# Feed-forward down projections: outputs of groups 0 to 9 staged by ScalarE and added onto x in HBM by accumulating DMAs

**Profile.** One profiled execution on the slowest core, in us unless ns is written; L12 is line 12 of the kernel. 1 busy time (PEld: TensorE's weight loads), 2 busy tenths in 40 slices (PEclk: granted clock), 3 DMA queues, 4 the chain that ended last, 5 costly groups with the idle time before them and its releaser, 6 DMA issues.

```text
span 2515.4 us, 41773 instructions
## 1 busy us (share of the span) xinstructions
PE 2483.0 (99%) x16340; PEld 2425.8 (96%) x16340; DVE 1724.6 (69%) x2796; ACT 1060.5 (42%) x1836; POOL 849.0 (34%) x527
## 2 busy tenths in 40 slices
PE   8999999999999999999999999999999999999998
PEld 7999999999999999998999999899999999999998
DVE  8877497666666666786655665649766666666678
ACT  5755253333333333334444444615433333333333
POOL 2001324334444333443333333023334344333341
PEclk9999999999999999999999999999999999999999
DMA  4112311111111111133233332411111111111112
GB/s 145 49 45 67 105 33 51 51 51 51 51 51 47 47 47 44 46 145 121 91 100 96 100 103 88 156 59 34 51 51 51 51 51 47 46 48 45 43 51 94
DMA packets 102770, 170.17 MB, mean 68 GB/s; under 512 B 11909, under 2 KB 50309, under 8 KB 102318
## 3 DMA queue, kind: packets, MB, share of 16 engines
q1 hardware_dynamic: 96622, 145.19, 17.9%
q10 hardware_dynamic: 5952, 22.30, 2.4%
HBM read 145.93 MB, written 26.23 MB: 68 GB/s over the span
## 4 chain that ended last, share of the span: by engine, by line
PE 78%; DVE 6%; ACT 1%; issue 1%; DVEq 0%; ACTq 0%
PE psum L1369 19%; PE psum L1225 12%; PE psum L1227 12%; PE psum L1226 12%; PE psum L1431 4%; PE psum L1435 3%; PE psum L1433 3%; PE psum L1465 2%; PE psum L1111 2%; PE psum L1489 2%; PE psum L1477 1%; PE psum L1668 1%; DVE line L2377 1%; DVE inverse_rms L2389 1%; DVE line L2337 0%
## 5 line engine op out<-in xcount | busy, mean ns | idle before, releaser
L742 POOL TENSOR_TENSOR w_lo<-w_raw,w_hi 128x512 fp32r<-128x512 f32 x232 | 371.3, 1602 | 780.9 <-ACT w_hi L1793 780.3
L1225 PE MATMUL psum<-xn_hi,w_hi 128*128 128x352 f32 x1568 | 506.0, 323 | 4.5 <-DVE w_lo L742 3.8
L1227 PE MATMUL psum<-xn_lo,w_hi 128*128 128x352 f32 x1568 | 505.8, 323 | 0.0
L1226 PE MATMUL psum<-xn_hi,w_lo 128*128 128x352 f32 x1568 | 504.6, 322 | 0.0
L1793 ACT ACTIVATE w_hi<-w_raw 128x512 fp32r<-128x512 f32 x294 | 184.1, 629 | 535.6 <-DVE w_raw L2623 317.3
L1369 PE MATMUL psum<-h_hi,w_hi 128*128 128x352 f32 x1032 | 332.4, 322 | 1.0 <-DVE x L2714 0.9
L1369 PE MATMUL psum<-h_hi,w_lo 128*128 128x352 f32 x1032 | 333.1, 323 | 0.0
L1369 PE MATMUL psum<-h_lo,w_hi 128*128 128x352 f32 x1032 | 332.4, 322 | 0.0
L1225 PEld LDWEIGHTS psum<-xn_hi,w_hi 128*128 128x128 f32 x1568 | 294.4, 188 | 6.7 <-DVE w_lo L742 2.8
L1227 PEld LDWEIGHTS psum<-xn_lo,w_hi 128*128 128x128 f32 x1568 | 295.9, 189 | 0.0
L1226 PEld LDWEIGHTS psum<-xn_hi,w_lo 128*128 128x128 f32 x1568 | 294.8, 188 | 0.0
(11 more groups left out here) (362 smaller groups left out, 5533.7 us busy)
## 6 DMA issues: line engine op xcount, KB each, us to landing
w_raw<-in_w SPq DMA_DIRECT2D x190, 256.0 KB, 2.8
w_raw<-in_w SPq DMA_DIRECT2D x56, 512.0 KB, 3.6
w_raw_third<-in_w SPq DMA_DIRECT2D x98, 256.0 KB, 2.9
k_pages<-in_cache_k SPq DMA_DIRECT2D x128, 64.0 KB, 2.0
v_pages<-in_cache_v SPq DMA_DIRECT2D x128, 64.0 KB, 2.0
scratch_line<-scratch_row ACTq DMA_DIRECT2D x1, 4608.0 KB, 20.8
x<-in_x SPq DMA_DIRECT2D x8, 528.0 KB, 8.5
scratch_x<-x ACTq DMA_DIRECT2D x1, 4224.0 KB, 13.5
```

The lines of the kernel that those rows point to most:

```text
L742: return eng.tensor_tensor(out_lo, op_src(op), out_hi.bitcast(F32), ALU.subtract).then_inc(FS[l][LOW[op][0]], 1)
L1225: pe.matmul(out, op_hi(op)[:, k, :], hi, start=start, stop=False, skip_group_check=True)
L1226: pe.matmul(out, op_lo(op)[:, k, :], hi, start=False, stop=False, skip_group_check=True)
L1227: return pe.matmul(out, op_hi(op)[:, k, :], lo, start=False, stop=True, skip_group_check=True)
```

**Timings so far.**

| what | value |
|---|---|
| time, median of 3 runs | 2516.66 us (2516.47 to 2517.02) |
| span of the profiled execution | 2515.4 us |
| PE busy | 2483.0 us, 99% |
| DVE busy | 1724.6 us, 69% |
| ACT busy | 1060.5 us, 42% |
| POOL busy | 849.0 us, 34% |
| DVE additions to x, L2714 | 176 of 1251 ns, 220.1 us |
| PE idle before the down matmuls L1369, released by these additions | 0.9 us |
| DMA | 170.17 MB, mean 68 GB/s |

**Task.**

```python
def conv_ffn(x, buf, w_up, conv_w, conv_b, w_down):
    u = x @ w_up
    u_full = jnp.concatenate([buf.astype(u.dtype), u], axis=1)
    uc = causal_dwconv(u_full, conv_w, conv_b)
    new_buf = u_full[:, -(FFN_CONV_W - 1):]
    val, gate = uc[..., :D_FF], uc[..., D_FF:]
    return (jax.nn.gelu(gate) * val) @ w_down, new_buf
...
        x = x + y
        y, fbuf = conv_ffn(rmsnorm(x, p['norm_ffn'][l]), ffn_buf0[l], p['ffn_w_up'][l],
                           p['ffn_conv_w'][l], p['ffn_conv_b'][l], p['ffn_w_down'][l])
        new_fbuf.append(fbuf)
        x = x + y
```

**Change tried.** The outputs of groups 0 to 9 are no longer added onto x in SBUF. The eight tiles of x are stored to HBM at the start of the block, as they are made. ScalarE then copies each output from PSUM to one of two lines (the places of x's tiles 0 and 1), and GpSimd issues a DMA that adds the line onto x in HBM. Before the down weights of group 10 are loaded, x is loaded back, and the outputs of groups 10 and 11 are added by VectorE as before. VectorE's list is reordered, since the additions have left it.

```diff
--- before.py
+++ after.py
@@ -604,8 +604,10 @@
         FULL = dict(u_state=2 * FT, u_used=2 * FT, tap_done=2 * FT, vc_ready=FT, gc_ready=FT, gg_ready=FT, hf_ready=FT,
                     hh_ready=FT, hl_ready=FT, tail_out=16, op_hi=len(OP), op_lo=LOWS["op_lo"], dve_lo=LOWS["dve_lo"], mm=len(STEP),
                     w_sums=2 * (FT - 1), t3_sum=FT - 1, t4_sum=FT - 1, xh=KT, xl=KT, s_base=4, s_sum=16, s_hi=16, s_lo=16, copied=3 * (FT - 1),
-                    k_read=2 * FT, a_read=2 * FT, b_read=FT, c_read=FT, x_read=KT * GROUPS)
+                    k_read=2 * FT, a_read=2 * FT, b_read=FT, c_read=FT, x_read=KT * (GROUPS - 2))
         FSEMS = {n: sem(n) for n in FULL}
+        x_added = [sem("x_added0"), sem("x_added1")]
+        x_last = sem("x_last")
 
         class Layer:
 
@@ -756,6 +758,19 @@
             else:
                 wait_half(eng, l, op)
 
+        def staged(o):
+            return X[:, o % 2, :]
+
+        def wait_added(eng, l, g, o):
+
+            n = 4 * (l * (GROUPS - 2) + g) + o // 2
+            if n:
+                eng.wait_ge(x_added[o % 2], 16 * n)
+
+        def wait_all_added(eng, l):
+            for s in range(2):
+                eng.wait_ge(x_added[s], 16 * 4 * (GROUPS - 2) * (l + 1))
+
         def first_third(line):
             return line[:, FW - 1:FW - 1 + CH]
 
@@ -825,6 +840,9 @@
 
             def halves(l):
                 for half, (b, n, held) in HALF.items():
+                    if half == ("d", GROUPS - 2, 0):
+                        wait_all_added(sp, l)
+                        sp.dma_start(X[:, :, :], S["x"]).then_inc(x_back, 16)
                     if held is not None:
                         for name, m in half_over(held):
                             sp.wait_ge(*FS[l].at(name, m))
@@ -907,7 +925,7 @@
             sp.wait_ge(pages_in, 16)
             page = [sp.value_load(PT[0:1, c:c + 1], min_val=0, max_val=NPOOL - 1)
                     for c in range(NB * NPG)]
-            sp.wait_ge(x_out, 16)
+            sp.wait_ge(x_out, 16 * (KT + 1))
             sp.wait_ge(sq_done, 3 * KT)
             sp.wait_ge(nlo_done, 3 * KT)
             key_pages(0)
@@ -995,10 +1013,23 @@
                 pool.wait_ge(*q.at("op_hi", n + 1))
                 low_part(pool, l, op, out_hi, out_lo)
 
+            def add_staged(l, f, i):
+
+                g, o = (f - 2) // 2, 4 * (f % 2) + i
+                pool.wait_ge(*FS[l].at("x_read", KT * g + o + 1))
+                pool.dma_start(S["x"][:, o, :], staged(o), accum_op=ALU.add).then_inc(x_added[o % 2], 16)
+
             def ffn(l, a_end):
                 for op in OP:
                     if l and op[0] == "d" and op[1] == GROUPS - 1:
                         break
+                    if op[0] == "t1" and half_down(op[1] - 1):
+                        add_staged(l, op[1] - 1, 0)
+                    if op[0] == "t2" and half_down(op[1] - 1):
+                        add_staged(l, op[1] - 1, 1)
+                    if op[0] == "b22" and half_down(op[1] - 1):
+                        add_staged(l, op[1] - 1, 2)
+                        add_staged(l, op[1] - 1, 3)
                     if OP[op] < EARLY:
                         pool.wait_ge(acc_done, a_end - 1)
                     if not on_dve(op):
@@ -1358,8 +1389,10 @@
                                 free_of_pair(pair_before - 1)
                         elif g < GROUPS - 1 and o == outs[1]:
                             free_of_pair(pair_before)
+                        elif g < GROUPS - 2:
+                            pe.wait_ge(*q.at("x_read", n - 1))
                         else:
-                            pe.wait_ge(*q.at("x_read", n - 1))
+                            pe.wait_ge(x_last, o + KT * (g == GROUPS - 1) - 1)
                         for c in range(NCH):
                             for t in range(2):
                                 k, f = 2 * (o % 2) + t, 2 * g + t
@@ -1384,10 +1417,10 @@
             ffn(0, 1, A_OUT + KT)
 
 
-            pe.wait_ge(*FS[0].at("x_read", KT * GROUPS - 1))
+            pe.wait_ge(x_last, 2 * KT - 1)
             unit(U_A, A_A, lows=2 * KT)
             pe.wait_ge(w_lo, whole(U_A + 1))
-            pe.wait_ge(*FS[0].at("x_read", KT * GROUPS))
+            pe.wait_ge(x_last, 2 * KT)
             wait_room(pe, A_A + 1)
             for k in range(KT):
                 last = product((U_A + 1) % 2, k, A_A + 1, XNH[:, k, :], XNL[:, k, :], k == 0,
@@ -1754,6 +1787,7 @@
                 for k in range(KT - 1):
 
                     wait_read(act, a0 + k)
+                    act.dma_start(S["x"][:, k, :], X[:, k, :]).then_inc(x_out, 16)
                     square(r, k)
                     if l and k == 4:
                         for s in range(2):
@@ -1770,6 +1804,7 @@
                 for s in (1, 2, 3):
                     s_high(2, s)
                 wait_read(act, a0 + KT - 1)
+                act.dma_start(S["x"][:, KT - 1, :], X[:, KT - 1, :]).then_inc(x_out, 16)
                 square(r, KT - 1)
                 row_high(KT - 1)
                 act.activation(CARRY[:, 11 + 2 * l:12 + 2 * l], EPSC[:, :], ACT.Sqrt)
@@ -2012,6 +2047,18 @@
                         act.wait_ge(*q.at("mm", STEP["d", (f - 3) // 2, KT - 1] + 1))
                     act.activation(h_hi(f), Z[2][:, 0:T], ACT.Copy).then_inc(q["hh_ready"], 1)
 
+                def stage(f, i):
+
+                    g, o = (f - 2) // 2, 4 * (f % 2) + i
+                    if f == 2 and i == 0:
+                        act.wait_ge(x_out, 16 * (KT + l * (KT + 1)))
+                        act.wait_ge(*q.at("xl", KT))
+                        act.wait_ge(*q.at("s_sum", 16))
+                    act.wait_ge(*q.at("mm", STEP["d", g, o] + 1))
+                    wait_added(act, l, g, o)
+                    z = down_banks(g, o)
+                    act.activation(as_acc(staged(o)), PS[:, z:z + 3, 0:CH], ACT.Copy).then_inc(q["x_read"], 1)
+
                 def before_next(f):
 
                     if half_down(f):
@@ -2020,11 +2067,15 @@
                         top(l, ("b11", f + 1))
                         tap(f, 0)
                         top(l, ("b21", f + 1))
+                        stage(f, 0)
                         tap(f, 1)
                         top(l, ("t1", f + 1))
+                        stage(f, 1)
                         gelu(f)
                         top(l, ("t2", f + 1))
+                        stage(f, 2)
                         high_h(f)
+                        stage(f, 3)
                     elif f + 1 < FT:
                         if f:
                             top(l, ("b11", f + 1))
@@ -2078,7 +2129,7 @@
 
 
             for k in range(KT):
-                act.wait_ge(*FS[0].at("x_read", KT * (GROUPS - 1) + k + 1))
+                act.wait_ge(x_last, KT + k + 1)
                 act.activation(XNH[:, k, :], X[:, k, :], ACT.Copy).then_inc(nhi_done, 1)
             act.dma_start(S["x"], X[:, :, :]).then_inc(x_out, 16)
             for k in range(KT):
@@ -2099,7 +2150,7 @@
                 if h >= 2:
                     act.wait_ge(s_done, 16 * (h - 1))
                 elif h == 0:
-                    act.wait_ge(x_out, 16)
+                    act.wait_ge(x_out, 16 * (KT + 1))
                 act.activation((QHI, KHI)[k][h % 2][:, :], RAW[n % 2][:, 0:SEQ], ACT.Copy
                                ).then_inc(qkh_done, 1)
 
@@ -2712,7 +2763,7 @@
                 dve.wait_ge(*FS[l].at("mm", STEP["d", g, o] + 1))
                 z = down_banks(g, o)
                 dve.tensor_tensor(as_acc(X[:, o, :]), PS[:, z:z + 3, 0:CH], as_acc(X[:, o, :]), ADD
-                                  ).then_inc(FS[l]["x_read"], 1)
+                                  ).then_inc(x_last, 1)
 
             def ffn(l, s_low):
                 q = FS[l]
@@ -2813,9 +2864,9 @@
                 def outs(*at):
 
                     for o in at:
-                        if f < FT - 1:
-                            x_add(l, (f - 2) // 2, 4 * (f % 2) + o)
-                        elif l:
+                        if o == 0:
+                            dve.wait_ge(x_back, 16 * (1 + 2 * l))
+                        if l:
                             final_add(2 * o)
                             final_add(2 * o + 1)
                         else:
@@ -2864,24 +2915,24 @@
                     conv_start(f, 0)
                     if f < FT - 1:
                         conv_end(f, 0)
-                        outs(0)
                         weight_low(l, ("b11", f + 1))
                     else:
                         outs(0)
                         conv_end(f, 0)
                     conv_start(f, 1)
-                    outs(1)
-                    conv_end(f, 1)
                     if f < FT - 1:
+                        conv_end(f, 1)
                         first_sums(l, f + 1)
                         weight_low(l, ("b21", f + 1))
-                    outs(2)
-                    gated(f)
-                    outs(3)
```

(9 more changed lines are left out.)

**Estimate beforehand.** The prediction took TensorE to bound both feed-forward stages; to 2517 us it added 40 waits of 2.0 us, 80 us, plus 1 to 3 us for x's stores and load back, giving 2600 us, range 2572 to 2628.

**Effect.** The kernel now needs 3.3% more time.

| | before | after |
|---|---|---|
| time, median | 2516.75 us (2516.47 to 2517.02) | 2598.26 us (2596.89 to 2599.9) |
| ratio | 1 | 1.0327 (95% interval 1.0312 to 1.0341) |
| span of the profiled execution | 2515.4 us | 2596.0 us |

The kernel is 81.5 us slower, by four runs of each. First the page of the kernel after: busy time of each engine, then the queues (packets, MB, share of 16 engines' span).

The account below looks back on a forecast made before the run.

Parts of the forecast that it names:

- TensorE bounds the stage and VectorE's additions cost nothing there: Both feed-forward stages: TensorE busy throughout, 625 matmuls in 100 us, so removing VectorE's 160 additions to x saves nothing.
- The fourth output waits for the second copy, 40 times: Behind each of 20 up tiles of two layers, the fourth output's PSUM banks wait until ScalarE copies the second output.
- The chain to the second copy: first copy, tap, convolution, sum, split, second copy: Per up tile, from the first output's last matmul at 788.36 us: second copy ends at 796.3, fourth output due at 794.3.
- About 2.0 us each, 80 us in all: TensorE stands about 2.0 us behind each up tile, 20 tiles in each of two layers, 40 x 2.0 = 80 us.
- The stores of x and its load back, 1 to 3 us: At the layers' edges, storing x to HBM and loading it back adds 1 to 3 us.
- The accumulating DMAs fit: DMAs adding onto x: a slot is reused some 5 to 20 us later, so expected to fit; otherwise the time is longer.
- The strongest way to no loss: Sum and second copy come before 794.3 us, TensorE never waits, time stays 2517 us; chance within 0.2% was 0.06.

**Why the prediction was right.**

The main cause of the 81.5 us (2516.75 to 2598.26, ratio 1.0327) is the order of ScalarE's list, not the DMAs and not the copies. The fourth of the four down outputs behind an up tile takes the PSUM banks of the second. ScalarE's copy of the second stood behind its split of t1, which waits for a VectorE sum, which waits for a convolution, whose tap (the step of ScalarE from which that convolution goes on) stood behind ScalarE's first copy. With only the second copy moved ahead of the split the kernel took 2516.1 us beside 2515.19 of the kernel before: all of the loss is in that one place in the list.

Step by step:

- *TensorE bounds the stage and VectorE's additions cost nothing there.* Right: 1251 ns x 160 = 200 us of additions left VectorE, and with the second copy moved ahead of the split the time is that of before (ratio 1.0002).
- *The fourth output waits for the second copy, 40 times.* Right: TensorE's list of waits has ScalarE's copies 40 times, 67.5 us.
- *The chain to the second copy: first copy, tap, convolution, sum, split, second copy.* Counted from the first output's last matmul (788.36 us in the trace before, 812.29 after), it was forecast and measured so:

| | forecast | measured |
|---|---|---|
| first copy ends | 1.4 us | 1.42 us |
| tap ends | 2.7 us | 2.58 us |
| weight sum ends | 6.1 us | 6.06 us |
| split ends | 6.8 us | 6.79 us |
| second copy ends | 7.9 us | 7.72 us |
| fourth output starts | 7.9 us, due at 5.9 | 7.78 us |

- *About 2.0 us each, 80 us in all.* Right, and a little high: 77 to 78 us. The loss per tile is larger than the 1.66 us that the trace writes as TensorE's idle time. Two matmuls follow each other in 0.16 us though each is shown for 0.32, and the first behind a pause holds the next for 0.26: from the last before the pause to the second behind it are 820.33 - 818.08 = 2.25 us, where two steps of 0.16 stand without one. That is 1.93 us, and 40 times 77 us; by all 40 waits, 67.5 + 40 x 0.26 = 77.9 us. With the tap moved ahead of the first copy the wait shown was 13.6 us and the time lost 26 us, of which the same surplus explains 24 (13.6 + 10.4).
- *The stores of x and its load back, 1 to 3 us.* Neither shown nor ruled out: with the second copy moved ahead of the split, they and all else of the change leave 0.9 us (interval -1.8 to 3.0 us). The load back was issued at 1077.14 us, landed 13.9 us later and was done before the down weights of group 10 were fetched at 1100.75 us. What the 77.9 us leave over of the 81.5 has another part in it that the forecast did not have, the clock. Apart from its last microseconds, the profiled execution after had three short stretches at the lower clock, and that before had one; two of the three stand behind pauses of this change and cost 1.5 us each (below). The rest is within the 3 us by which four executions of the kernel after differ. So that the sum came to 2600 us and not some 2 us less is in part luck: the term for the stores stands where the clock and the scatter were.
- *The accumulating DMAs fit.* Right for the time, with little room. This was the step for which the kernel before had no row; the forecast had a line reused some 5 to 20 us later. The DMAs took 5.6 us from issue to landing, and ScalarE waited for them before 38 of its copies, 27.8 us in all. TensorE waited for none of that: with 8 KB in place of 528 KB each (16 of the 1056 columns) those waits are gone, and the kernel still took 2595.25 us (ratio 1.0324 to the kernel before), TensorE's wait the same 67.6 us.
- *The strongest way to no loss*, that the sum and the second copy come before the banks are needed, did not happen: the chain had no slack, as the prediction said. The swap that lets the second copy go ahead of the split gave just that time (2516.1 us).

The estimate held because the late chain is made of work on both sides that the trace before already had, with its lengths, tied to two events that the change leaves where they are: the end of the first output, and the moment 37 matmuls later at which the fourth is due.

**What to carry to other kernels.**

When an engine takes over the release of a buffer, read its list in order from the step before the release: every wait ahead of it is now a wait of the buffer's next writer, however idle the engine is. ScalarE was 53% idle and lost 81 us for the kernel by the order of two instructions. To size the loss, add up the chain from the last event that the change doesn't move, compare with when the buffer is due, and multiply; to find the cure, move the release ahead of any step that waits for something else.

**What the runs showed of the hardware.**

- A DMA of 528 KB that adds onto HBM took 5.6 us from GpSimd's issue to landing, a plain store of the same size from ScalarE's queue 2.8 us, and one of 8 KB that adds 2.3 us (all medians; the first two of the kernel after, the last of the same kernel with its DMAs cut to 16 of the 1056 columns):

```profile
scratch_x<-x POOLq DMA_DIRECT2D x160, 528.0 KB, 5.6
...
scratch_x<-x ACTq DMA_DIRECT2D x16, 528.0 KB, 2.8
```

```profile
scratch_x<-x POOLq DMA_DIRECT2D x160, 8.0 KB, 2.3
```

The Trainium skill, "DMA: Bandwidth & Descriptors", section "Anatomy of one DMA — SWDGE (gpsimd) path", fits a DMA issued by GpSimd by 2.0 us and the bytes at 436 GB/s. By that fit, an estimate, 8 KB would take 2.0 us and 528 KB 3.2 us: near the small add (2.3 us), while the large add takes 5.6 us, and here the measurement decides.

- GpSimd was busy 0.87 us with each of these DMAs, whether 528 KB (0.876) or 8 KB (0.874). The rows of the kernel after:

```profile
L1020 POOL DMA_DIRECT2D scratch_x<-x x160 | 140.1, 876 | 310.8 <-ACT x L2060 310.8
L2060 ACT ACTIVATE x<-psum 128x1056 f32<-128x1056 f32 x160 | 167.1, 1045 | 118.3 <-PE psum L1402 90.5
```

The Trainium skill, "Perfetto Trace Analysis", section "DMA Instruction — SWDGE (GPSIMD)", says that the interval shown ends when the descriptors are written and not when the data has landed; the trace agrees, with 0.88 us busy beside 5.6 us to landing.

- Behind the first of the 40 pauses the granted clock fell for a moment in the profiled execution of the kernel after (the last microseconds of each execution, where it falls in all of them, are left out here). In the same 10 us that kernel and the one with its DMAs cut to 16 columns had (busy time of each engine with its instructions in brackets, then granted clock, DMA share and GB/s):

```profile
400.00:410.00 10.00, 8.24 (x41) 7.94 (x41) 4.18 (x7) 5.57 (x7) 4.69 (x4) 0.83 0.47 79
```

```profile
400.00:410.00 10.00, 8.24 (x52) 7.95 (x51) 5.70 (x11) 6.05 (x7) 4.70 (x5) 1.00 0.10 3
```

TensorE stood until 402.25 us, and from 403.3 to 406.8 us its matmuls came 0.29 us apart and not 0.16, at the lower of its two levels (1.2 GHz); 12 matmuls took 3.5 us in place of 1.9, a loss of 1.5 us. The same happened behind the first pause of the second feed-forward block, where TensorE stood until 1830.05 us. It happened a third time in the attention, at 1635.6 us, shortly behind a pause of 1.05 us. In the kernel before it happened once, behind a pause of 2.7 us that ended at 231.70 us. The second and third of the kernel after:

```profile
1830.00:1840.00 10.00, 9.95 (x52) 9.96 (x53) 4.38 (x7) 4.47 (x5) 4.71 (x5) 0.83 0.55 81
1630.00:1640.00 10.00, 7.45 (x81) 6.01 (x78) 9.11 (x28) 7.80 (x23) 0.00 (x0) 0.83 0.09 36
```

And the one of the kernel before:

```profile
230.00:240.00 10.00, 8.30 (x42) 8.30 (x43) 9.79 (x12) 5.51 (x6) 0.53 (x1) 0.83 0.17 54
```

Each fall follows a pause, but a pause alone doesn't bring it: the other 38 pauses of the kernel after have none, nor has any of the 40 in the kernel with its DMAs cut, and the pause at 231 us is in the kernel after too, without a fall. What decides is not settled.
